# Experts: two steps of two experts and one of two further tiles, with a ring of three

**Trace summary.** How to read it: one execution, slowest core, us unless ns; L and a number is a source line. 1 busy time by engine, 2 the same in 40 slices (tenths; PEclk the granted TensorE clock), 3 DMA queues, 4 the chain that set the end, 5 groups by cost and what they waited for, 6 DMA issues and landing times. The chain is left out here.

```text
span 2752.1 us, 38902 instructions
## 1 busy us (share of the span) xinstructions
PE 2533.0 (92%) x15170; PEld 1863.9 (68%) x15170; DVE 1146.1 (42%) x1593; ACT 952.1 (35%) x1367; POOL 1000.8 (36%) x495
## 2 busy tenths in 40 slices
PE   7999998999999899999899999999878899589996
PEld 5776776788877577777678887777577687233334
DVE  5443422565653622342256655343744513411113
ACT  4443432444433333343254442343422322211112
POOL 5221521444366232152244437642121442223330
PEclk9999999999999889999999999999999999699998
DMA  3111321222266111132122217422000221699992
GB/s 129 69 47 39 111 96 54 100 91 91 76 221 224 59 46 46 46 115 84 67 99 94 91 68 250 170 85 76 2 4 17 93 76 62 238 406 356 381 370 103
DMA packets 76284, 333.94 MB, mean 121 GB/s; under 512 B 17113, under 2 KB 21209, under 8 KB 51801
## 3 DMA queue, kind: packets, MB, share of 16 engines
q1 hardware_dynamic: 62336, 313.98, 30.8%
q0 software_dynamic: 13824, 18.19, 1.9%
HBM read 372.67 MB, written 16.78 MB: 142 GB/s over the span
## 5 line engine op out<-in xcount | busy, mean ns | idle before, releaser
L227 PE MATMUL bank<-dense_s_hi,dense_w_hi 128*128 128x512 f32 x672 | 267.0, 397 | 14.5 <-POOL dense_w_lo L702 8.9
L228 PE MATMUL bank<-dense_s_lo,dense_w_hi 128*128 128x512 f32 x672 | 261.9, 390 | 0.0
L229 PE MATMUL bank<-dense_s_hi,dense_w_lo 128*128 128x512 f32 x672 | 261.8, 390 | 0.0
L702 POOL TENSOR_TENSOR dense_w_lo<-weights,dense_w_hi 128x1024 fp32r<-128x1024 f32 x77 | 199.1, 2586 | 93.5 <-ACT dense_w_hi L671 90.6
L1497 DVE TENSOR_TENSOR hidden<-up_y 128x512 f32 x44 | 158.3, 3598 | 64.6 <-ACT up_y L1461 64.0
L229 PE MATMUL bank<-xn_r,weights_r 128*128 128x512 f32 x448 | 176.7, 394 | 0.0
L227 PEld LDWEIGHTS bank<-dense_s_hi,dense_w_hi 128*128 128x128 f32 x672 | 126.0, 188 | 55.3 <-POOL dense_w_lo L702 17.2
L1858 DVE SCALAR_TENSOR_TENSOR xn<-mix,xn 128x1024 f32<-128x1024 f32 x64 | 113.5, 1773 | 117.1 <-DMA mix<-in_modulation 106.0
L3075 PE MATMUL bank<-moe_weights,mix 128*64 128x512 f32 x320 | 143.8, 600 | 8.7 <-DMA experts_more_up<-in_experts_up,moe_more_up 8.5
L1474 POOL TENSOR_TENSOR up_w_lo<-weights,up_w_hi 128x2048 fp32r<-128x2048 f32 x22 | 101.5, 4616 | 126.7 <-ACT up_w_hi L1449 126.7
L227 PE MATMUL bank<-xn_r,mix_r 128*128 128x512 f32 x352 | 141.9, 403 | 5.5 <-DVE up_xn_lo_r L345 5.4
(11 more groups left out here) (707 smaller groups left out, 6140.4 us busy)
## 6 DMA issues: line engine op xcount, KB each, us to landing
weights<-in_w_up SPq DMA_DIRECT2D x44, 1024.0 KB, 4.8
moe_weights<-in_experts_up SPq DMA_DIRECT2D x40, 1024.0 KB
mix<-in_modulation SPq DMA_DIRECT2D x64, 512.0 KB, 5.2
weights<-in_w_xattn SPq DMA_DIRECT2D x24, 1024.0 KB, 4.8
weights<-in_experts_up SPq DMA_DIRECT2D x24, 1024.0 KB
weights<-in_w_down SPq DMA_DIRECT2D x44, 512.0 KB, 4.0
moe_weights<-in_experts_down SPq DMA_DIRECT2D x40, 512.0 KB, 10.3
weights<-in_w_attn SPq DMA_DIRECT2D x8, 1536.0 KB, 6.6
```

The source lines that it names most:

```text
L227: nc.tensor.matmul(out, left.hi, right.hi, start=first, stop=False)
L228: nc.tensor.matmul(out, left.hi, right.lo, start=False, stop=False)
L229: return nc.tensor.matmul(out, left.lo, right.hi, start=False, stop=last)
L702: nc.gpsimd.tensor_tensor(w[b].lo[:, :], units.rows(b, 0, D, 0, D), w[b].hi[:, :], ALU.subtract).then_inc(w_split, 1)
```

**Timings so far.**

- time, median of 3 runs: 2757.28 us
- profiled execution, its own time: 2754.07 us
- span of the profile: 2752.1 us
- TensorE busy over the span: 2533.0 us (92%)
- mean granted clock of TensorE: 0.966 of full speed
- time of packets in SyncE's DMA queue: 30.8% of 16 engines' span

**Reference program.**

```
flat_idx = g_idx * EXPERTS_PER_GROUP + e_idx          # 2 experts of each token
cw = jnp.sum(jax.nn.one_hot(flat_idx, N_EXPERTS) * wts[..., None], axis=1)
for e in range(N_EXPERTS):                            # 32
    he = jax.nn.silu(t @ w1e[e]) * (t @ w3e[e])       # 1024 -> 256, twice
    out = out + cw[:, e:e + 1] * (he @ w2e[e])        # 256 -> 1024
```

**Modification.** The 48 tiles are put in another order: two steps of two experts each, then one step of two further tiles, eight times over. Further tiles get two up buffers, each loaded whole. The experts' ring has three places in place of four; the memory for its fourth place goes. The tables of places and the buffers of the final norm are fitted to it.

```diff
-MAIN_PLACE = tuple(e + e // 2 for e in range(EXPERTS))
-MORE_PLACE = tuple(3 * o + 2 for o in range(MORE))
+MAIN, OTHER = 0, 1
+RING = 3
+STEP_TILES = []
+for _q in range(MORE // 2):
+    STEP_TILES += [((MAIN, 4 * _q), (MAIN, 4 * _q + 1)), ((MAIN, 4 * _q + 2), (MAIN, 4 * _q + 3)), ((OTHER, 2 * _q), (OTHER, 2 * _q + 1))]
+STEP_OF = {tile: n for n, pair in enumerate(STEP_TILES) for tile in pair}
+STEP_COLUMN = [(tile + (EXPERTS if kind == OTHER else 0)) // 2 for (kind, tile), _ in STEP_TILES]
...
-        slots = [t[:, :] for t in g.ring.slots] + [sb(f"weights{i}", [P, SLOT])[:, :] for i in range(5)]
+        slots = [t[:, :] for t in g.ring.slots] + [sb(f"weights{i}", [P, SLOT])[:, :] for i in range(2 * RING - SLOTS)]
...
-        self.main_ups = [ups[2 * i:2 * i + 2] for i in range(4)]
-        self.main_downs = [downs[2 * i:2 * i + 2] for i in range(4)]
+        self.main_ups = [ups[2 * i:2 * i + 2] for i in range(RING)]
+        self.main_downs = [downs[2 * i:2 * i + 2] for i in range(RING)]
...
     def load_up(self, sp, e):
         for s in range(2):
-            sp.dma_start(self.main_ups[e % 4][s], self.w_up[(2 * e + s) * P:(2 * e + s + 1) * P, :]).then_inc(self.up_ready[e % 4], 16)
+            sp.dma_start(self.main_ups[e % RING][s], self.w_up[(2 * e + s) * P:(2 * e + s + 1) * P, :]).then_inc(self.up_ready[e % RING], 16)
 
     def load_down(self, sp, e):
         for j in range(2):
-            sp.dma_start(self.main_downs[e % 4][j], self.w_down[e * P:(e + 1) * P, j * D:(j + 1) * D]).then_inc(self.down_ready[e % 4], 16)
+            sp.dma_start(self.main_downs[e % RING][j], self.w_down[e * P:(e + 1) * P, j * D:(j + 1) * D]).then_inc(self.down_ready[e % RING], 16)
...
-            for e in range(4):
+            for e in range(RING):
...
-        more_ups = [sb(f"more_up{s}", [P, moe.UP])[:, :] for s in range(2)]
+        more_ups = [[sb(f"more_up{b}_{s}", [P, moe.UP])[:, :] for s in range(2)] for b in range(2)]
...
-            for e in range(4, EXPERTS):
-                sp.wait_ge(up_done, main_step[e - 4] + 1)
+            for e in range(RING, EXPERTS):
+                sp.wait_ge(up_done, main_step[e - RING] + 1)
                 moe.load_up(sp, e)
-                sp.wait_ge(down_done, 2 * main_step[e - 4] + 2)
+                sp.wait_ge(down_done, 2 * main_step[e - RING] + 2)
                 moe.load_down(sp, e)
...
             def load_more_up(o):
+                if o >= 2:
+                    pool.wait_ge(up_done, more_step[o - 2] + 1)
                 for s in range(2):
-                    if o > 0:
-                        pool.wait_ge((up_half_done, up_done)[s], more_step[o - 1] + 1)
-                    nc.gpsimd.indirect_dma_start(out=more_ups[s], out_offset=None, in_=moe.w_up,
+                    nc.gpsimd.indirect_dma_start(out=more_ups[o % 2][s], out_offset=None, in_=moe.w_up,
                                                  in_offset=bass.IndirectOffsetOnAxis(ap=moe.more_up[:, s, o:o + 1], axis=0),
-                                                 bounds_check=2 * EXPERTS * P - 1, oob_is_err=False).then_inc(more_up_ready[s], 16)
+                                                 bounds_check=2 * EXPERTS * P - 1, oob_is_err=False).then_inc(more_up_ready[o % 2], 16)
...
-            for here in more_ups:
+            for here in more_ups[0] + more_ups[1]:
...
-            pool.wait_ge(cleared, 2)
-            load_more_up(0)
+            pool.wait_ge(cleared, 4)
             for o in range(2):
+                load_more_up(o)
                 load_more_down(o)
...
-                for o in range(MORE - 1):
-                    if more_step[o] == n + 1:
-                        load_more_up(o + 1)
...
                     if more_step[o] == n:
+                        load_more_up(o + 2)
                         pool.wait_ge(down_done, 2 * n + 2)
                         load_more_down(o + 2)
...
-                weights, more = [], None
-                for place in (2 * n, 2 * n + 1):
-                    if place in main_at:
-                        e = main_at[place]
-                        pe.wait_ge(moe.up_ready[e % 4], 32 * (e // 4) + 32)
-                        weights.append(moe.main_ups[e % 4])
+                weights = []
+                for kind, e in STEP_TILES[n]:
+                    if kind == MAIN:
+                        pe.wait_ge(moe.up_ready[e % RING], 32 * (e // RING) + 32)
+                        weights.append(moe.main_ups[e % RING])
                     else:
-                        more = more_at[place]
-                        weights.append(more_ups)
+                        pe.wait_ge(more_up_ready[e % 2], 32 * (e // 2) + 32)
+                        weights.append(more_ups[e % 2])
                 for k in range(KT):
-                    if k % 4 == 0 and more is not None:
-                        pe.wait_ge(more_up_ready[k // 4], 16 * more + 16)
                     for half, w in zip(halves, weights):
                         mm = nc.tensor.matmul(g.bank[2 + n % 2][half, :], xt[n % 2][:, k, half],
                                               w[k // 4][:, k % 4 * 2 * FE:(k % 4 + 1) * 2 * FE], start=(k == 0), stop=(k == KT - 1))
-                    if k == KT // 2 - 1:
-                        mm.then_inc(up_half_done, 1)
                 mm.then_inc(up_done, 1)
```

More of the change, by code:

```diff
@@ L2713, in __init__ @@
         self.pair_rows = dram("moe_pair_rows", 2 * T)
-        slots = [t[:, :] for t in g.ring.slots] + [sb(f"weights{i}", [P, SLOT])[:, :] for i in range(5)]
+        slots = [t[:, :] for t in g.ring.slots] + [sb(f"weights{i}", [P, SLOT])[:, :] for i in range(2 * RING - SLOTS)]
         last = g.xn[:, :, :].rearrange("p k n -> p (k n)")
         ups, downs = [t[:, 0:self.UP] for t in slots], [t[:, self.UP:SLOT] for t in slots]
-        self.main_ups = [ups[2 * i:2 * i + 2] for i in range(4)]
-        self.main_downs = [downs[2 * i:2 * i + 2] for i in range(4)]
+        self.main_ups = [ups[2 * i:2 * i + 2] for i in range(RING)]
+        self.main_downs = [downs[2 * i:2 * i + 2] for i in range(RING)]
         self.more_downs = [last[:, i * 2 * D:(i + 1) * 2 * D] for i in range(2)]
         self.slots = slots
-        self.up_ready, self.down_ready = [sem(f"up_ready{i}") for i in range(4)], [sem(f"down_ready{i}") for i in range(4)]
+        self.up_ready, self.down_ready = [sem(f"up_ready{i}") for i in range(RING)], [sem(f"down_ready{i}") for i in range(RING)]
         self.w_up, self.w_down = A["experts_up"], A["experts_down"]
@@ L2908, in _ @@
             do(v.tensor_tensor(start[:, :, :], start[:, :, :], past[:, :, :], ALU.add))
-            do(v.tensor_scalar(start[:, :, :], start[:, :, :], 3.0, -1.0, ALU.mult, ALU.add))
+            do(v.tensor_scalar(start[:, :, :], start[:, :, :], 1.0, EXPERTS - 1.0, ALU.mult, ALU.add))
             do(v.tensor_tensor(start[:, :, :], start[:, :, :], expert[:, :, :], ALU.subtract))
@@ L2948, in stage_experts @@
     halves = (slice(0, HALF), slice(HALF, P))
-    main_at, more_at = ({place: i for i, place in enumerate(places)} for places in (MAIN_PLACE, MORE_PLACE))
-    main_step, more_step = [p // 2 for p in MAIN_PLACE], [p // 2 for p in MORE_PLACE]
+    main_step, more_step = [STEP_OF[MAIN, e] for e in range(EXPERTS)], [STEP_OF[OTHER, o] for o in range(MORE)]
     with ExitStack() as ctx:
@@ L2955, in stage_experts @@
         more_up_ready, more_down_ready = ([sem(f"more_{what}_ready{i}") for i in range(2)] for what in ("up", "down"))
-        up_half_done = sem("up_half_done")
         turned, turn_read_act, turn_read_dve = sem("turned"), sem("turn_read_act"), sem("turn_read_dve")
@@ L2970, in stage_experts @@
         pair_rows = [moe.slots[t][:, 0:2 * D] for t in range(TT)]
+        spare = [*moe.slots[4:6], *more_ups[0]]
         diagonal = [[sb(f"diagonal{c}_{t}", [P, P])[:, :] for t in range(TT)] for c in range(2)]
-        squares = [moe.slots[4 + t][:, D:2 * D] for t in range(TT)]
-        roots = [moe.slots[4 + t][:, 2 * D:2 * D + P] for t in range(TT)]
-        inverse = [moe.slots[4 + t][:, 2 * D + P:2 * D + 2 * P] for t in range(TT)]
+        squares = [spare[t][:, 0:D] for t in range(TT)]
+        roots = [spare[t][:, D:D + P] for t in range(TT)]
+        inverse = [spare[t][:, D + P:D + 2 * P] for t in range(TT)]
         x_of = [g.x[:, :, t * P:(t + 1) * P] for t in range(TT)]
@@ L3000, in gather @@
                 nc.gpsimd.indirect_dma_start(out=rows[n % ROWS_AHEAD], out_offset=None, in_=moe.rows,
-                                             in_offset=bass.IndirectOffsetOnAxis(ap=moe.token[:, n:n + 1], axis=0),
+                                             in_offset=bass.IndirectOffsetOnAxis(ap=moe.token[:, STEP_COLUMN[n]:STEP_COLUMN[n] + 1], axis=0),
                                              bounds_check=T - 1, oob_is_err=False).then_inc(gathered[n % ROWS_AHEAD], 16)
             def load_more_up(o):
+                if o >= 2:
+                    pool.wait_ge(up_done, more_step[o - 2] + 1)
```

(24 more changed lines are left out.)

**Predicted.** TensorE was taken to set the pace, 12.0 us a step, with transfers close behind. Eight groups lose about 75 us, less 9.9 us and a few us of other waits: about 60 us net, so 2818 us, range 2790 to 2848.

**After the run.** New time over old: 1.0317, so slower.

The changed kernel takes 2845.05 us (median of 4 runs, 2840.96 to 2846.59) against 2754.64 us before (4 runs): ratio 1.0317, 95% interval 1.0301 to 1.0334, or 90 us more.

A forecast was written before the change was run, and what follows sets the result against it.

The forecast's parts named there:

- the 12 us: Experts' loader, in order, waits for a step's down matmuls: about 12 us in which nothing moves.
- The fourth expert's up load: Before a group's second step: about 8 us for two loads with issue, 5 us of TensorE work, 3 us idle.
- 6 MB, about 17 us with latency: Before the next group's first step: 15.4 us at 410 GB/s, about 12 us of work, 5 to 6 us idle.
- Eight groups lose about 75 us: Experts' stage: a group of three steps takes about 45.5 us for 36, so eight lose about 75 us.
- 9.9 us and a few more come back: Experts' stage: 9.9 us and a few us of other weight waits go from the loss of about 75 us.
- about 60 net: Whole kernel: about 75 us lost less the waits removed, about 60 us net.
- TensorE's clock may fall: Experts' stage, worse side: clock may fall in repeated idle time (0.95 in the early stretch with waits); no us given.
- The waits for the single up buffer: Further tiles' up matmuls: the change removes these waits, a gain of 9.9 us.
- The strongest way to the other side: Experts' stage: if loads land within TensorE's other work, only the 9.9 us gain is left, 2747 us.

**Why the prediction was right in kind and 27 us short.**

The prediction was 2818 us, 2790 to 2848; measured were 2845 us. It forecast 60 us more than before, and it came to 90.

**The main cause.** With three places and two steps of two experts in a row, the experts' weights are asked for too late. TensorE waited 81.0 us for them, in 15 waits, where the kernel before waited 3.6 us. In a group of three steps nothing much moves for 12 us (19 GB/s) while the loader, the queue that issues the experts' loads in order, stands at a wait for down matmuls; then 6 MB are asked for at once. The prediction had this mechanism, the 12 us included. Putting the fourth place back took the kernel from 2845 to 2791 us. With three places and only the loader's order of asking changed it took 2817 us, and the waits shrank by 26.4 us. With both, no wait for experts' weights was left, and the kernel took 2774 us. The ring of three in the order of before took 2827 us, so the ring alone is 71 of the 90 us in that order, and the new order on top of it some 15 to 20.

The Trainium skill, Perfetto Trace Analysis, section Optimization Strategy, says that the same gap repeating on the engine that should be saturated can mean too few buffers; the trace agrees, with seven waits of 7.5 to 8.5 us, one before each group but the first, and the run with the fourth place confirms it.

Point by point:

- *The fourth expert's up load can be hidden behind 5 us of other work only, so about 3 us of idle time before the second step.* Right: 8 waits, 24.7 us, 3.1 us each.
- *6 MB, about 17 us with latency, against 12 us of work, so 5 to 6 us before a group's first step and about 1 us of backlog.* The mechanism is right, the size short: 7 waits, 56.2 us, 8.0 us each. From the end of the down matmuls to the landing it was 20.3 us in the group that begins at 2601 us of the span, not 17. The DMA was busy for 95% of that time and moved 7.4 MB, not 6.3: with them went 0.57 MB of rows that GpSimd gathers and scatters, and about 0.5 MB of the next loads, which the loader asks for from 2641.7 us on. So the 6.3 MB came at about 310 GB/s, where the prediction took the 410 GB/s of a stretch as theirs alone. The loader's 3.5 us of issuing were left out too, but the DMA was already busy (share 0.97) 1.3 us after it began, so they are a small part.
- *Eight groups lose about 75 us; 9.9 us and a few more come back.* The waits rose from 13.5 to 81.0 us, by 67.5, where the prediction had about 60 net. Counting eight first-step waits for seven hid part of the short size, which was luck.
- *TensorE's clock may fall.* This was the term that was named and given no price. After 13 of the 15 waits the up matmuls took 8.6 to 9.5 us in place of 7.0 to 7.1: 23.2 us in all. The granted clock is 0.50 at the end of such a wait, the lower of the two levels, 1.2 GHz, after 8 us in which TensorE did nothing. The kernel before had some slow up matmuls as well: over all 24 steps, what goes beyond 7.02 us a step is 4.5 us before and 24.6 after, so 20.1 us are new. With the 67.5 us of waits that makes 87.6 of the 87.9 us by which the stage grew. The Trainium skill, TensorE: Matmul & The Clock Gate, section HAM oscillation, describes matmuls that start slow after every wait for a transfer; the trace agrees after all seven waits of 7.5 to 8.5 us and six of the eight shorter ones. The time does not come back in full: with small matmuls of no use in the waits, 17 us of slow matmuls were gone and the kernel was 8 us faster, with overlapping intervals. That part of the slowness hides waits that would otherwise be there is a reading of that trace, not shown.
- *The waits for the single up buffer, 9.9 us, are a gain.* They went to 0, but the order alone does not earn that. In the run with four places and the better loader the further tiles cost 25.0 us of waiting again. That the longer groups hid it in the changed kernel is likely, but was not tested.
- *The strongest way to the other side: every load lands within TensorE's other work, and 2747 us are left.* No run came to it; the best form of the new order took 2774 us.

So the mechanism held, and what was mis-sized is the sum: no price on the clock, 20.1 us by the trace, which is the larger part, and some 2 us too little in each first-step wait, which left the waits 7.5 us short in all. A few us more lie outside the stage. 2845 us lies inside the range, at its edge.

What stays open: the remaining 16 us of the run with four places and the reordered loader. The trace puts 25.0 us of waiting on further tiles' weights there, 19.2 of it in the first two groups, where these loads took 20.2 and 13.5 us to land beside a busy DMA; no run removed it.

**What to carry to other kernels.**

Count for each load the time between the moment it can be asked for and its use, in the issuing engine's own order, not by free buffers alone: a load whose place is free still stands behind the wait of the one ahead of it. Taking one place from a ring that was just deep enough added 71 us to a stage of 309 us here, though the bytes were the same and the DMA had room (busy for half of the time between 2592 and 2602 us in that run). Size a burst of loads by what else the DMA moves in that time, too: the 6 MB came at about 310 GB/s, not 410. Price TensorE's clock into every new wait, as an upper bound: taking away 17 us of slow matmuls gave 8 us here.

**What the runs showed of the hardware that was not expected.**

- A float32 matmul over 512 columns took 0.86 us with a 128-column weight tile (17 in 14.59 us) and 0.44 us with a 64-column one (16 in 7.02 us, the two tiles of a step in turn).
- A wait of about 2.4 us left the clock up in some cases and not in others: the up matmuls took 7.09 us after waits of 2.41 and 2.42 us and 8.79 us after one of 2.39 us. After all seven waits of 7.5 to 8.5 us they were slow.
